# A two-layer hybrid decoder step on one core: other places of the norm's small products, residuals ahead of weight splits, three accumulators per step

### What is the reference?

```python
def layer_norm(x, g, b):
    mu = jnp.mean(xf, axis=-1, keepdims=True)
    var = jnp.mean(jnp.square(xf - mu), axis=-1, keepdims=True)
    return ((xf - mu) * lax.rsqrt(var + NORM_EPS) * g + b).astype(x.dtype)
...
def conv_ffn(x, s_ffn, w_in, w_dw, b_dw, w_out):
    u = x @ w_in
    c, s_ffn = causal_dwconv(u, s_ffn, w_dw, b_dw)
    a, g = jnp.split(c, 2, axis=-1)
    return (jax.nn.silu(g) * a) @ w_out, s_ffn
...
    for layer in range(DEPTH):
        if layer % 2 == 0:
            h, sg, sr = gla_retention_mixer(...)
        else:
            h, sc = short_conv_mixer(...)
        x = layer_norm(ALPHA * x + h, ln1_g[layer], ln1_b[layer])
        h, sf = conv_ffn(x, ...)
        x = layer_norm(ALPHA * x + h, ln2_g[layer], ln2_b[layer])
```

### Which lines change?

- The variance products of a norm come earlier in the first half, and there are two for each block of tokens instead of one: the last sum of squares (tile 6 with tile 7) is no longer added to the others on VectorE, but goes into the same accumulator with a product of its own. The spread products come earlier in the first half.
- In `first_pair` the mean comes at the fourth tile instead of the third, and the spread of the second half three tiles later. The second unit of the pair too waits tile by tile. In the second half three accumulators (two of the first unit, one of the second) take each tile, and the fourth follows.
- On VectorE the second half's centering stands ahead of a weight split, in the long norm the residuals stand ahead of the split of the same step, and the splits of units 2 and 3 at the kernel's beginning stand further ahead.

```diff
--- before.py
+++ after.py
@@ -787,8 +787,10 @@
             def ln_var(n, h):
 
                 e.wait_ge(sem("ln_squares"), 2 * n + h + 1)
+                e.wait_ge(sem("ln_added"), (KD - 3) * (2 * n + h + 1))
                 for i, (t0, c) in enumerate(TOKENS[h]):
-                    mm = e.matmul(bank(6 + h, P, i * P, P), ln_s2[:, t0:t0 + P], ones[:, :], start=True, stop=True)
+                    e.matmul(bank(6 + h, P, i * P, P), tmp[:, 6, t0:t0 + P], ones[:, :], start=True, stop=False)
+                    mm = e.matmul(bank(6 + h, P, i * P, P), ln_s2[:, t0:t0 + P], ones[:, :], start=False, stop=True)
                 mm.then_inc(sem("ln_var"), 1)
 
             def ln_spread(n, h):
@@ -848,8 +850,8 @@
                     if f == 0 and h == 0:
                         e.wait_ge(lo_made, u + j + 1)
                     out_wait(n, q)
-                    at, piece = {(1, 0, 1): (4, lambda: ln_mean(n, 0)), (2, 1, 1): (1, lambda: ln_var(n, 0)),
-                                 (3, 0, 1): (0, lambda: ln_spread(n, 0))}.get((j, f, h), (None, None))
+                    at, piece = {(1, 0, 1): (4, lambda: ln_mean(n, 0)), (2, 0, 1): (6, lambda: ln_var(n, 0)),
+                                 (2, 1, 1): (4, lambda: ln_spread(n, 0))}.get((j, f, h), (None, None))
                     mm = mm_half(e, out_acc(q, h), u + j, f, h, range(KD), h_hi, h_lo, at=at, piece=piece)
                     mm.then_inc(out_done, 1)
                     if n and (j, f, h) == (1, 1, 0):
@@ -885,8 +887,8 @@
                                 out_wait(n, q)
                             at, piece = None, None
                             if h and n < 3:
-                                at, piece = {(0, 0): (4, lambda: ln_mean(n, 0)), (1, 1): (1, lambda: ln_var(n, 0)),
-                                             (2, 0): (2, lambda: ln_spread(n, 0))}.get((g, f), (None, None))
+                                at, piece = {(0, 0): (4, lambda: ln_mean(n, 0)), (1, 0): (6, lambda: ln_var(n, 0)),
+                                             (1, 1): (4, lambda: ln_spread(n, 0))}.get((g, f), (None, None))
                             elif h:
                                 at, piece = {(0, 1): (0, turn_y_0), (2, 0): (0, turn_y_1)}.get((g, f), (None, None))
                             mm = mm_half(e, out_acc(q, h), uu, f, h, range(k0, k0 + k), h_hi, h_lo, g == 0, g == 2, at, piece)
@@ -898,24 +900,36 @@
             def first_pair(n, u):
 
                 x0 = KD + 2 * KD * n
-                for h in range(2):
-                    e.wait_ge(lo_made, u + 1)
+
+                def step(s, f, h, k):
+                    return k_step(e, u + s, f, k, (h,), lambda half: acc_half(2 * s + f, half), x_hi, x_lo,
+                                  (sem("x_hi_made"), x0 + KD * h + k + 1), (sem("x_made"), x0 + KD * h + k + 1))
+
+                e.wait_ge(lo_made, u + 1)
+                for k in range(KD):
+                    if k == 3:
+                        ln_mean(n, 1)
+                    for f in range(2):
+                        if k == 0:
+                            e.wait_ge(out_free, 16 * n + 13 + 2 * f)
+                        step(0, f, 0, k)
+                e.wait_ge(lo_made, u + 2)
+                for f in range(2):
                     for k in range(KD):
-                        if h == 0 and k == 2:
-                            ln_mean(n, 1)
-                        for f in range(2):
-                            if k == 0:
-                                e.wait_ge(out_free, 16 * (n + 1) if h else 16 * n + 13 + 2 * f)
-                            mm = k_step(e, u, f, k, (h,), lambda half: acc_half(f, half), x_hi, x_lo,
-                                        (sem("x_hi_made"), x0 + KD * h + k + 1), (sem("x_made"), x0 + KD * h + k + 1))
-                            if k == KD - 1 and h:
-                                mm.then_inc(tile_done, 1)
-                    e.wait_ge(lo_made, u + 2)
-                    for f in range(2):
-                        at, piece = ((5, lambda: ln_var(n, 1)), (2, lambda: ln_spread(n, 1)))[f] if h == 0 else (None, None)
-                        mm = mm_half(e, acc_half(2 + f, h), u + 1, f, h, range(KD), x_hi, x_lo, at=at, piece=piece)
-                        if h:
+                        if (f, k) == (0, 5):
+                            ln_var(n, 1)
+                        if (f, k) == (1, 5):
+                            ln_spread(n, 1)
+                        step(1, f, 0, k)
+                e.wait_ge(out_free, 16 * (n + 1))
+                for k in range(KD):
+                    for s, f in ((0, 0), (0, 1), (1, 0)):
+                        mm = step(s, f, 1, k)
+                        if k == KD - 1:
                             mm.then_inc(tile_done, 1)
+                for k in range(KD):
+                    mm = step(1, 1, 1, k)
+                mm.then_inc(tile_done, 1)
 
             def ffn(l):
                 u = U_IN[l]
@@ -1344,6 +1358,7 @@
                 n = 2 * NU if g < V_LN else N_V
                 ins = e.tensor_copy(vecs[:, g, 0:n], bank(4, P, g * 88, n))
             link(ins)
+            stage_lo(e, 2)
 
             e.wait_ge(sem("past_turned"), 1)
             def conv_past(j):
@@ -1368,6 +1383,7 @@
                 e.tensor_tensor(past_ffn[:, l], past_ffn[:, l], scratch, ALU.add).then_inc(sem("past_made"), 1)
                 e.wait_ge(sem("past_made"), l + 2)
             e.memset(ones_one[:, :], 1.0).then_inc(sem("vecs_made"), 1)
+            stage_lo(e, 3)
 
             e.wait_ge(sem("gate_ln"), 1)
             for g in range(2):
@@ -1375,7 +1391,6 @@
             ins.then_inc(sem("gate_read"), 1)
             e.wait_ge(sem("gate_read"), 1)
             e.tensor_tensor(log_a[:, :, :], gate_m[:, :, :], gate_t[:, :, :], ALU.subtract).then_inc(sem("log_a_made"), 1)
-            stage_lo(e, 2)
             e.wait_ge(sem("log_a_made"), 1)
             for g in range(2):
                 for c in range(NC):
@@ -1550,7 +1565,6 @@
             e.wait_ge(sem("tables_loaded"), 48)
             link(e.tensor_copy(masks[:, :, :], mask_rows[:, :, :]))
             level_diff(0)
-            stage_lo(e, 3)
             stage_lo(e, 4)
             steps = [[lambda n=n: level_step(n)] for n in range(LEVELS + 1)] + [
                 [gla_decayed, lambda: rotate(q_r, (0, 1), 5)], [lambda: rotate(q_r, (2, 3), 5)],
@@ -1612,9 +1626,7 @@
 
                 lo, hi = HALVES[h]
                 e.wait_ge(sem("ln_squared"), KD * (2 * n + h + 1))
-                link(e.tensor_tensor(tmp[:, 6, lo:hi], tmp[:, 6, lo:hi], tmp[:, 7, lo:hi], ALU.add))
-                e.wait_ge(sem("ln_added"), (KD - 3) * (2 * n + h + 1))
-                e.tensor_tensor(ln_s2[:, lo:hi], ln_s2[:, lo:hi], tmp[:, 6, lo:hi], ALU.add).then_inc(sem("ln_squares"), 1)
+                e.tensor_tensor(tmp[:, 6, lo:hi], tmp[:, 6, lo:hi], tmp[:, 7, lo:hi], ALU.add).then_inc(sem("ln_squares"), 1)
 
             def inverse(n, h):
 
@@ -1652,8 +1664,8 @@
 
             def norm_second(n, m):
 
+                center(n, 1, range(KD))
                 stage_lo(e, m + 1)
-                center(n, 1, range(KD))
                 squares(n, 1)
                 inverse(n, 1)
                 scale(n, 1, range(KD))
@@ -1663,9 +1675,9 @@
 
                 pieces = out_pieces(3)
                 for k in range(10):
-                    stage_lo(e, u + k + 2)
                     if k % 3 == 2:
                         residual(n, pieces, range(4 * (k // 3), 4 * (k // 3) + 4))
+                    stage_lo(e, u + k + 2)
                 residual(n, pieces, (12, 13))
                 if n == 3:
                     return
```

### What does the profiler show before the change?

The page is one execution under the profiler, slowest core; times in us unless marked ns, Lnnn a source line. Parts: engine busy times, 40 slices in busy tenths (PEclk is TensorE's granted clock), DMA queues, the critical chain, the costliest instruction groups (busy, mean ns, idle before and its releaser), DMA issues.

```text
span 1401.7 us, 23752 instructions
## 1 busy us (share of the span) xinstructions
PE 1342.4 (96%) x10737; PEld 1315.6 (94%) x10737; DVE 681.6 (49%) x964; ACT 484.1 (35%) x697; POOL 115.8 (8%) x108
## 2 busy tenths in 40 slices
PE   7799999999989999999999899999899999999996
PEld 6699999899989999999999899999899999999995
DVE  3447852215566555555223534445565656562225
ACT  3242323013274344444111543332743434441111
POOL 3000002100150000000000420001500000000003
PEclk9899999678999999999999999999999999999998
DMA  8123212421123222222231222221132222222421
GB/s 254 31 80 93 71 44 70 123 76 31 61 79 103 91 91 91 91 91 83 98 98 61 91 91 91 91 91 63 61 120 91 91 91 91 91 83 84 121 82 61
DMA packets 123592, 122.46 MB, mean 87 GB/s; under 512 B 2481, under 2 KB 121164, under 8 KB 123476
## 3 DMA queue, kind: packets, MB, share of 16 engines
q1 hardware_dynamic: 112916, 115.32, 25.5%
q10 hardware_dynamic: 10432, 5.24, 1.3%
q0 software_dynamic: 144, 0.39, 0.1%
HBM read 114.79 MB, written 6.55 MB: 87 GB/s over the span
## 4 chain that ended last, share of the span: by engine, by line
PE 87%; ACT 4%; DVE 3%; DMA 3%; POOL 2%; issue 0%; POOLq 0%; ACTq 0%; SPq 0%; DVEq 0%
PE ps L350 25%; PE ps L352 25%; PE ps L351 24%; DMA w_raw<-in_w_ffn_out 2%; PE ps L369 2%; PE ps L562 2%; POOL x_lo L1001 1%; ACT w_hi L332 1%; DVE w_lo L339 1%; PE ps L707 1%; PE ps L373 1%; ACT x_hi L1219 1%; ACT x L1220 1%; POOL ln_s L997 1%; PE ps L695 1%; PE ps L698 1%
## 5 line engine op out<-in xcount | busy, mean ns | idle before, releaser
L350 PE MATMUL ps<-x_hi,w_hi 128*128 128x256 f32 (+1 forms) x2144 | 620.4, 289 | 10.5 <-DVE w_lo L339 9.8
L352 PE MATMUL ps<-x_hi,w_lo 128*128 128x256 f32 (+1 forms) x2144 | 614.2, 286 | 0.0
L351 PE MATMUL ps<-x_lo,w_hi 128*128 128x256 f32 (+1 forms) x2144 | 612.3, 286 | 0.0
L350 PEld LDWEIGHTS ps<-x_hi,w_hi 128*128 128x128 f32 x2144 | 413.3, 193 | 13.2 <-DVE w_lo L339 10.3
L351 PEld LDWEIGHTS ps<-x_lo,w_hi 128*128 128x128 f32 x2144 | 414.1, 193 | 0.1
L352 PEld LDWEIGHTS ps<-x_hi,w_lo 128*128 128x128 f32 x2144 | 413.1, 193 | 0.0
L339 DVE TENSOR_TENSOR w_lo<-w_raw,w_hi 128x2048 fp32r<-128x2048 f32 (+2 forms) x103 | 234.9, 2281 | 222.3 <-ACT w_hi L332 222.0
L350 PE MATMUL ps<-h_hi,w_hi 128*128 128x264 f32 (+1 forms) x896 | 255.5, 285 | 8.5 <-DVE x L1592 8.5
L351 PE MATMUL ps<-h_lo,w_hi 128*128 128x264 f32 (+1 forms) x896 | 253.0, 282 | 0.0
L352 PE MATMUL ps<-h_hi,w_lo 128*128 128x264 f32 (+1 forms) x896 | 252.7, 282 | 0.0
L332 ACT ACTIVATE w_hi<-w_raw 128x2048 fp32r<-128x2048 f32 (+2 forms) x103 | 192.5, 1869 | 154.4 <-DMA w_raw<-in_w_ffn_out 144.4
(11 more groups left out here) (239 smaller groups left out, 1121.5 us busy)
## 6 DMA issues: line engine op xcount, KB each, us to landing
w_raw<-in_w_ffn_in SPq DMA_DIRECT2D x44, 1024.0 KB, 4.9
w_raw<-in_w_ffn_out SPq DMA_DIRECT2D x16, 1024.0 KB, 5.2
w_raw<-in_w_mix_in SPq DMA_DIRECT2D x14, 1024.0 KB, 5.1
w_raw<-in_w_sc_in SPq DMA_DIRECT2D x12, 1024.0 KB, 5.0
w_raw<-in_w_ffn_out SPq DMA_DIRECT2D x8, 768.0 KB, 4.5
w_raw<-in_w_mix_out SPq DMA_DIRECT2D x4, 1024.0 KB, 5.2
w_raw<-in_w_sc_out SPq DMA_DIRECT2D x4, 1024.0 KB, 5.1
x_tok<-in_x_prompt SPq DMA_DIRECT2D x2, 1024.0 KB, 7.5
```

The source lines that it names most:

```text
L350: e.matmul(out, wh, xh[:, k, lo:hi], start=(first and i == 0), stop=False)
L351: e.matmul(out, wh, xl[:, k, lo:hi], start=False, stop=False)
L352: mm = e.matmul(out, wl, xh[:, k, lo:hi], start=False, stop=(last and i == len(ks) - 1))
```

### What were the times without the change?

| | before |
|---|---|
| time, median of 3 runs | 1399.6 us (1398.44 to 1401.21) |
| profiled execution's own time | 1403.55 us |
| its span | 1401.7 us |
| mean granted TensorE clock | 0.965 |
| TensorE busy | 1342.4 us (96%) |
| VectorE busy | 681.6 us (49%) |
| ScalarE busy | 484.1 us (35%) |
| GpSimd busy | 115.8 us (8%) |
| chain that ended last | PE 87%, ACT 4%, DVE 3%, DMA 3%, POOL 2% |

### What happened to the run time?

Run time went down by 1.3%.

The changed kernel took 1383.05 us (median of 4 runs, 1377.77 to 1384.27) against 1400.4 us before: ratio 0.9872, 95% interval 0.9847 to 0.9897. Repeated on another occasion it took 1384.06 us against 1401.44 us: ratio 0.9877, interval 0.9862 to 0.9892. So it is faster by 17.4 us, where 24.3 us were forecast. The profiled execution took 1383.89 us with a span of 1382.1 us, 19.7 us less than the span before (taken before rounding); its mean granted clock is 0.975.

A forecast was written before the change was run, and what follows sets the result against it. The prediction took TensorE to set the end (busy 96% of the span, 87% of the chain), through its waits and clock. It summed 9.8 + 2 + 7.5 + 5 - 3 + 3 = 24.3 us off, so 1375.5 us, range 1365 to 1385.

The forecast's parts named there:

- 9.8 + 2: Kernel's beginning: TensorE's 9.8 us wait for w_lo goes, and about 2 us return from the lower clock after it.
- 7.5 of 8.5 us of waits: Long projections: with the residual ahead of the late split on VectorE, 7.5 us of seven waits totalling 8.5 us go.
- 5 us of waits saved: Three norms: of 13.4 us of waits before the variance products and for x_lo, 5 us go.
- 3 us for the doubled products: Norms: doubled variance products cost about 1 us per norm, by 0.94 us for six records; minus 3 us.
- 3 us of clock returned: Two norms at a granted clock of 0.83: fewer gaps give 3 us back.
- 2 us for the earlier spread: Long norm: the earlier spread lets the chain run about 2 us ahead.
- half a microsecond for VectorE's sum: Short norms: variance waits mostly for GpSimd's sums, so only VectorE's add of about 0.5 us goes.
- most of the waits for x_lo: Norms: nine products per tile, about 1.08 us, match ScalarE's tile; most of 6.5 us covered, later spread gives some back.
- The one rival named for the other side: New dense and sparse places: some 55 us more at half clock cost about 28 us, ending at 1403 us; slower 0.03.

### Why was the prediction right in direction and 7 us too high in its gain?

**The main cause.** The kernel became 17.4 us faster mainly because the weight split of the second unit no longer stands behind the gate's logarithm on VectorE. Before, VectorE had to wait until ScalarE had the gate ready, and only then came the split (w_lo) that TensorE needed. This is the chain of work from 46 us on (start, length, what):

```profile
46.36 1.29 ACT gate_t L1051 x2
...
50.05 1.08 ACT gate_t L1054
...
51.15 1.44 DVE gate_m L1374 x2
...
52.61 1.24 DVE log_a L1377
53.85 2.21 DVE w_lo L339
...
56.11 0.58 PE ps L350
```

In the changed kernel the split starts at 30.50 us. TensorE's wait of 9.8 us for it is gone, and with it 13.7 us at half clock, from 46.8 to 60.4 us; up to the 144th projection product the kernel gained 11.8 us, as forecast (9.8 + 2). With the two moved splits alone the kernel took 1387.8 us against 1402.0 us, and its trace shows that nothing later took the gain back. The traces of the kernels before and after are 19.7 us apart: 11.8 us are this, 9.2 us the residuals, 3.2 us the attention, and the norms and the first stretch took 3.7 and 0.9 us back.

**The residuals.** The prediction said that the long projections would lose 7.5 of 8.5 us of waits once the residual (VectorE's addition to x) stands ahead of the late weight split. The waits fell by 8.0 us, and the two projections gained 4.47 and 4.71 us, 9.2 in all: the mechanism was right and the term somewhat too small. With the splits and the residuals alone the kernel took 1375.9 us.

**The norms: this step failed.** The prediction summed them to a gain of 5 us: 5 us of waits saved, 3 us for the doubled products, 3 us of clock returned. The traces show a loss of 3.7 us (3.47, 0.05 and 0.17 in the three norms). The two last terms came about as forecast: six more records of the variance products made their place 0.64 us longer (1.33 us from the first of them to the next projection product instead of 0.69), which makes an estimated 1.1 us for the ten more in each norm, and the third norm was spared 6.8 us at half clock, some 3.4 us. What failed is the 5 us of waits. TensorE waited 15.1 us in the three norms before (6.9 for the variance, 6.5 for x_lo, 1.7 for the mean and the residual) and 17.9 us after (5.3 for the variance, 8.9 for x_lo, 2.8 for w_lo, 0.9 for x_hi and the mean): 2.8 us more instead of 5 us less. These three sizes add up to some 2.7 us of the 3.7 us of loss; the last 1 us isn't resolved. With the splits and residuals alone and no edit of the norms the kernel was 7 to 8 us faster than the whole change, and its two short norms, at full clock, were 3.5 and 3.3 us shorter. Three parts make up the 3.5 us of the first norm, each with a run of its own, about 1.3, 1.7 and 0.6 us:

- *The centering ahead of the split.* It was meant to start the squares earlier, but ScalarE was busy with x_hi and x anyway: in the first norm the squares began at 384.13 us, right behind the last x (383.64 us). The split moved instead onto GpSimd's first sum of squares, which stood still beside it: 2.80 us instead of 0.76. With the two in their old order the short norms were 1.3 and 1.2 us shorter, and the kernel took 1377.8 us against 1384.1 us. Of these 6.2 us about 2.5 us are the swap's by the traces; the rest goes along with a higher granted clock in those executions and isn't shown to be. The prediction had not priced this swap at all. The Trainium skill, "SBUF — State Buffer", section "Who interferes with whom", says that a VectorE instruction with two SBUF inputs contends with a GpSimd instruction that reads SBUF, that the ports they share are an exclusive lock, and that issue order decides who blocks. The trace agrees: the split reads two tiles in SBUF, the sum reads SBUF too, and the sum, which began 0.50 us behind the split, ended 0.61 us behind it.
- *The doubled products and the earlier places.* The prediction gave the long norm 2 us for the earlier spread and the short norms half a microsecond for VectorE's sum. But in the short norms TensorE waits for GpSimd's sum instead, 2.6 us where it waited 2.3 us before. There too the scaling stands behind a residual that waits for the projection's next piece, so an earlier spread is of no use, and the products that moved into the pieces ahead make it later. With this part alone added, the first norm took 76.0 us between the same products instead of 74.3, and the kernel 1379.2 us instead of 1375.9, about 2 us of it at the same granted clock. The long norm gained by it, though: 53.0 us instead of 54.4 us before, with 6.8 us at half clock in both.
- *Three accumulators per step, with the later mean and spread.* The prediction let the accumulators cover most of the waits for x_lo. With the new first pair alone added, the kernel took 1375.6 us instead of 1375.9, which is no difference, and the first norm 74.9 us instead of 74.3. TensorE's waits for x_lo rose to 9.1 us instead of 6.4. By the traces the reason is again a weight split, one that stops GpSimd in the second half in every kernel here, also in those without this order: x_lo comes late at whatever rate the products go. No run moved that split away, so this is a reading and not shown by an experiment.

```profile
398.95 0.39 PE L373 MATMUL ps<-x_lo,w_hi 128*128 128x264 f32 x1 [0.75 <-POOL x_lo L1015]
402.70 0.39 PE L373 MATMUL ps<-x_lo,w_hi 128*128 128x264 f32 x1 [1.28 <-POOL x_lo L1015]
...
400.15 2.50 POOL L1015 TENSOR_TENSOR x_lo<-x,x_hi 128x264 fp32r<-128x264 f32 x1 [0.25 <-ACT x L1234]
...
399.22 2.83 DVE L339 TENSOR_TENSOR w_lo<-w_raw,w_hi 128x2048 fp32r<-128x2048 f32 x1
```

These are the changed kernel's TensorE, GpSimd and VectorE in the second half of the first norm. The third x_lo began while the split ran and took 2.50 us instead of 0.75; TensorE waited 1.28 us for it, after 0.75 us for the first.

**The long norm** gained nothing in the whole change, although its first half was scaled earlier. A part of the lead was lost on ScalarE. There the rounding of a weight unit stands in the middle of the x_hi tiles, and that unit had not been loaded yet:

```profile
770.75 0.59 ACT L1234 ACTIVATE x<-x,vecs 128x256 f32<-128x256 f32 x1
773.41 1.91 ACT L332 ACTIVATE w_hi<-w_raw 128x2048 fp32r<-128x2048 f32 x1 [2.08 <-DMA w_raw<-in_w_sc_in]
775.24 0.58 ACT L1233 ACTIVATE x_hi<-x,vecs 128x256 fp32r<-128x256 f32 x1
```

In the kernel before, the same rounding waited for nothing:

```profile
783.55 0.60 ACT L1219 ACTIVATE x_hi<-x,vecs 128x256 fp32r<-128x256 f32 x1 [1.16 <-DVE x L1629]
...
787.50 1.90 ACT L332 ACTIVATE w_hi<-w_raw 128x2048 fp32r<-128x2048 f32 x1
789.30 0.58 ACT L1219 ACTIVATE x_hi<-x,vecs 128x256 fp32r<-128x256 f32 x1
```

The first x_hi came at 767.30 us instead of 783.55 us, 16.3 us ahead where TensorE was 15.2 us ahead; the first one after the rounding came at 775.24 us instead of 789.30 us, only 14.1 us ahead. The lead of 1.1 us had become a lag of 1.1 us. This reading is of the two traces; no run was made to undo it. It isn't the whole account either: the kernel with the variance products and the earlier places, but without the swap of the centering and the new first pair, had the same wait for the weight unit (2.2 us) and a long norm 1.4 us shorter than the whole change, with 6.8 us at half clock in both. Its waits for x_lo there were 3.7 us, where the whole change had 4.9 and the kernel before 2.1. So the other edits took back what the earlier places gave. It points to the new first pair: with that too, but without the swap, the norm took 53.4 us with 3.4 us at half clock, an estimated 51.7 us at full clock, where the kernel without both comes to 49.6 us.

**The clock.** The prediction expected 3 us back in the norms, and 3.4 us came there, in the third one. More came in the attention, which it had not counted: 51.2 us at half clock instead of 58.0, and half of these 6.8 us is about the 3.2 us gained there. Over the traces this stretch was at half clock for 34.1 to 58.0 us while its instructions stayed the same, so how much of the 3.2 us belongs to the change stays open. The one rival named for the other side, more half clock than before, did not come: the mean granted clock was 0.975 instead of 0.965.

**Luck.** Errors cancelled here. In the pair of traces the norms came out 8.7 us worse than summed, and 3.2 us in the attention and 1.7 us in the long projections made up for part of it. Nothing in the prediction stood for the attention's share; without it the time would have been about 1386 us by this estimate, just outside the stated range of 1365 to 1385 us. The forecast of 1375.5 us is nearly what the kernel without the norms' edits took, 1375.9 us, but this is a coincidence. By the prediction's own terms that kernel would gain 19.3 us (9.8 + 2 + 7.5), and it gained 26.1 us against 1402.0 us.

### What carries over to other kernels?

Before a wait is attacked by moving an operation forward, look at what else its input waits for: here ScalarE and a residual held the chain, and the moves only shifted other work onto it. A long VectorE operation on two SBUF tiles was here also a stop for GpSimd (2.50 and 2.80 us instead of 0.75), so its place must be chosen against GpSimd's chain, not only against VectorE's own. Compare executions at the same granted clock before a difference of a few microseconds is given to an edit. When a change has several parts, measure each one; here two parts made the gain, and those in the norms together gave some of it back.

### What did the runs show of the hardware that was not expected?

- GpSimd's operations of 0.75 us took 2.50 and 2.80 us where they began beside a weight split on VectorE, and the split took 2.69 to 2.83 us instead of 2.28 us where it began while GpSimd was at work. The 2.50 us stand also in the kernel with splits and residuals alone, so that standstill is no work of the norms' edits; the 2.80 us are. Neither is seen as idle time of its engine in the profile; only the length of one record shows it.
- The same attention instructions ran at half clock for 34.1, 47.8, 51.2 and 58.0 us in traces of different kernels. The profiled execution of the kernel with splits and residuals alone, with 34.1 us, took 1366.23 us; the other three executions of that kernel took 1375.78 to 1378.21 us.
